# Five tiles of a causal convolution on GpSimd in place of TensorE

**Trace summary.** The page is one execution under the profiler, slowest core; times in us unless marked ns, Lnnn a source line. Parts: engine busy times, 40 slices in busy tenths (PEclk is TensorE's granted clock), DMA queues, the critical chain, the costliest instruction groups (busy, mean ns, idle before and its releaser), DMA issues.

```text
span 1064.8 us, 18097 instructions; the slowest of 8 cores (1052.9 to 1064.8 us)
## 1 busy us (share of the span) xinstructions
PE 934.9 (88%) x5821; PEld 477.6 (45%) x5886; DVE 501.4 (47%) x853; ACT 399.4 (38%) x762; POOL 324.5 (30%) x423
## 2 busy tenths in 40 slices
PE   1288989999989887777888899999999989999997
PEld 1144545455446545444434444444434434444443
DVE  3244266378887679998577422211021621121043
ACT  2255243246537658778577411111021211111021
POOL 6111110101124578896566311120113211220111
PEclk9999999999989999999899999999989999999999
DMA  9944462978930000014633655554537684886402
GB/s 207 209 95 122 41 80 48 167 90 110 126 77 11 2 2 4 3 31 78 134 102 117 80 72 74 72 74 67 79 58 99 156 143 62 112 112 103 70 40 118
DMA packets 103391, 91.71 MB, mean 86 GB/s; under 512 B 21608, under 2 KB 92712, under 8 KB 103176
## 3 DMA queue, kind: packets, MB, share of 16 engines
q0 software_dynamic: 91280, 55.63, 41.0%
q1 hardware_dynamic: 12024, 34.94, 10.3%
HBM read 137.40 MB, written 8.78 MB: 137 GB/s over the span
## 4 chain that ended last, share of the span: by engine, by line
PE 66%; DVE 10%; issue 8%; DMA 8%; ACT 4%; POOL 3%; DVEq 1%; ACTq 0%; POOLq 0%; SPq 0%
PE ps L1173 13%; PE ps L1166 13%; PE ps L1212 10%; PE ps L805 8%; DMA arena<-w_ada 5%; PE ps L832 4%; PE ps L957 4%; PE ps L1228 4%; DVE arena L1583 2%; DVE arena L1803 2%; DMA arena<-w_up 2%; PE ps L892 1%; ACT arena L1373 1%; ACT arena L1445 1%; DVE arena L1745 1%
## 5 line engine op out<-in xcount | busy, mean ns | idle before, releaser
L1173 PE MATMUL ps<-arena 128*128 128x512 bf16 x690 | 166.7, 382 | 3.6 <-DMA arena<-w_up 2.9
L1859 DVE TENSOR_TENSOR arena<-arena,ps 128x512 bf16<-128x512 bf16 x88 | 60.5, 687 | 227.7 <-PE ps L1173 227.7
L1166 PE MATMUL ps<-arena 128*128 128x512 bf16 x690 | 165.1, 379 | 1.8 <-DVE arena L1838 1.0
L1475 ACT ACTIVATE arena<-ps 128x512 bf16<-128x512 f32 x88 | 52.6, 598 | 243.7 <-PE ps L1166 243.7
L805 PE MATMUL ps<-arena 128*128 128x512 bf16 x512 | 123.2, 387 | 3.0 <-DVE arena L1598 2.7
L1212 PE MATMUL ps<-arena 128*128 128x512 bf16 x517 | 117.9, 385 | 4.1 <-DVE arena L1875 2.4
L1173 PEld LDWEIGHTS ps<-arena 128*128 128x128 bf16 x704 | 69.2, 98 | 87.0 <-issue 4.9
L1166 PEld LDWEIGHTS ps<-arena 128*128 128x128 bf16 x704 | 68.8, 98 | 84.2 <-issue 2.3
L1583 DVE SCALAR_TENSOR_TENSOR arena<-arena 128x512 f32<-128x512 bf16 x108 | 81.1, 751 | 11.6 <-DVE arena L1583 0.5
L1212 PEld LDWEIGHTS ps<-arena 128*128 128x128 bf16 x528 | 52.0, 99 | 69.7 <-issue 10.3
L603 POOL DMA_DIRECT2D arena<-w_gate x22 | 20.1, 914 | 200.6 <-PE ps L1173 188.4
(11 more groups left out here) (192 smaller groups left out, 1456.7 us busy)
## 6 DMA issues: line engine op xcount, KB each, us to landing
arena<-x SPq DMA_DIRECT2D x32, 512.0 KB, 4.3
arena<-w_ada POOLq DMA_DIRECT2D x12, 1024.0 KB, 13.8
arena<-w_gate POOLq DMA_DIRECT2D x22, 512.0 KB, 8.2
arena<-w_up POOLq DMA_DIRECT2D x22, 512.0 KB, 10.1
arena<-w_down POOLq DMA_DIRECT2D x44, 256.0 KB, 4.3
out<-arena SPq DMA_DIRECT2D x16, 512.0 KB, 2.6
arena<-w_in POOLq DMA_DIRECT2D x16, 256.0 KB, 6.0
arena<-dftc SPq DMA_DIRECT2D x8, 256.0 KB, 3.9
```

Source lines behind the costliest of these rows:

```text
L1166: ins = pe.matmul(PB(gb), lhsT=wgs[n % 2][:, k, fi * 128:(fi + 1) * 128], rhs=h2T[:, k, tok0:tok0 + 512], start=(k == 0), stop=(k == 7))
L1173: ins = pe.matmul(PB(ub), lhsT=wus[n % 2][:, k, fi * 128:(fi + 1) * 128], rhs=h2T[:, k, tok0:tok0 + 512], start=(k == 0), stop=(k == 7))
L1475: act.activation(out=sg[tg], in_=PB(0 if tg == 0 else 2), func=AF.Silu).then_inc(*sgl.inc(hh, fc, tg))
L1859: dve.tensor_tensor(out=hT[:, fc, tg * 512:(tg + 1) * 512], in0=sg[tg], in1=PB(1 if tg == 0 else 3), op=ALU.mult).then_inc(*hid.inc(hh, fc ...
```

**Starting point.**

| what | value |
| --- | --- |
| median of 3 runs | 1072.06 us (1069.99 to 1101.43) |
| time of the profiled execution | 1066.39 us |
| span of its slowest core (core 4) | 1064.8 us |
| TensorE, matmuls | 934.9 us, 88% |
| VectorE | 501.4 us, 47% |
| ScalarE | 399.4 us, 38% |
| GpSimd | 324.5 us, 30% |
| L832, TensorE convolution, 128x512 | 266 matmuls, 64.5 us |
| L1583, VectorE convolution, 128x512 | 108 operations, 81.1 us |
| loads of w_ada | 12, 1024 KB each, 13.8 us to landing (median) |

**Task.**

```python
def conv_rows(u, w, bias, rows, row_len):
    b, L, ch = u.shape
    half = D_CONV // 2
    up = jnp.pad(u.reshape(b, rows, row_len, ch), ((0, 0), (0, 0), (half, half), (0, 0)))
    out = bias
    for k in range(D_CONV):
        out = out + up[:, :, k:k + row_len, :] * w[:, k]
    return out.reshape(b, L, ch)
...
    p = h @ (w_in if full else w_in[:, XBC_OFF:])
...
    xbc = jax.nn.silu(conv_rows(rest[..., :CONV_DIM], conv_w, conv_b, rows, row_len))
```

**Patch.** Tile g = 1 of the chunks 12, 14, 16, 18 and 20 is convolved by GpSimd: seven products of a shifted view with a column of weights, each (but the first) added to an accumulator in f32. The product and the addition are operations of their own, and two product buffers alternate. ScalarE writes the padded tile into a buffer for GpSimd and reads the accumulator eight items later. In GpSimd's program the tile of the chunk `chunks[p - 2]` stands behind the loads of step p, and ahead of those of step p + 1; that of chunk 20 stands last.

```diff
@@ -208,6 +208,7 @@
         padc = M.alloc([CT + 6], BF16)
         padv = [M.alloc([8, 70], BF16) for _ in range(2)]
         accv = [M.alloc([8, 64], F32) for _ in range(2)]
+        padp = M.alloc([8, 70], BF16)
         junkx = Arena(arena, off_xbcBC, base=off_zcm).alloc([D], BF16)
 
         ME = Arena(arena, off_ctx, base=off_xbcBC)
@@ -219,6 +220,9 @@
         dft = [t.bitcast(BF16).rearrange("p (a b) -> p a b", a=2) for t in xt]
         wz_lo = Arena(arena, off_zcm, base=off_uT).alloc([8, 512], BF16)
 
+        MP = Arena(arena, off_xbcBC, base=off_zcm)
+        accp = MP.alloc([8, 64], F32)
+        prodp = [MP.alloc([8, 64], F32) for _ in range(2)]
         MDt = Arena(arena, off_xbcBC, base=off_zcm + 2048)
         dtl = MDt.alloc([NCH, 24], F32)
         dA = MDt.alloc([NCH, 24], F32)
@@ -316,6 +320,7 @@
         padded = signal("act_pad")
         padz = signal("dve_pads")
         tap = signal("dve_tap")
+        ptap = signal("pool_tap")
         pevac_v = signal("dve_proj_out")
         pevac_a = signal("act_proj_out")
 
@@ -408,8 +413,9 @@
         conv_items = [n for n, (c, g) in enumerate(items) if 8 <= c < 22]
 
         by_dve = [n for n in conv_items if n >= 15 and (items[n][1] == 2 or (items[n][1] == 4 and 14 <= items[n][0] < 21))]
-        by_pe = [n for n in conv_items if n not in by_dve]
-        conv_outs = [[m for m in (n - 1, n - 4) if m >= 15 and m in (by_pe if m == n - 1 else by_dve)] for n in range(len(items) + 4)]
+        by_pool = [n for n in conv_items if n >= 15 and items[n][1] == 1 and items[n][0] in (12, 14, 16, 18, 20)]
+        by_pe = [n for n in conv_items if n not in by_dve and n not in by_pool]
+        conv_outs = [[m for m, by in ((n - 1, by_pe), (n - 4, by_dve), (n - 8, by_pool)) if m >= 15 and m in by] for n in range(len(items) + 4)]
         last_out = items[[m for outs_ in conv_outs for m in outs_][-1]]
 
         late = {n: c - 14 for n, (c, g) in enumerate(items) if c >= 14 and g == 4}
@@ -476,6 +482,24 @@
                 pool.wait_ge(*proj.at(chunks[p - 3], 4))
             pool.dma_start(out=wst[p % 3], in_=win_v[:, :, 128 * c:128 * c + 128]).then_inc(*wst_ld[p % 3].landed(c))
 
+        def pool_conv(pool, c):
+
+            n = items.index((c, 1))
+            w = convw_col[:, c - 8, :]
+            pool.wait_ge(*padded.at(c, 1))
+            if n != by_pool[0]:
+                pool.wait_ge(*pevac_a.at(*items[by_pool[by_pool.index(n) - 1]]))
+            else:
+                pool.wait_ge(*hlT_a.at(1, 1))
+            pool.tensor_scalar(out=accp, in0=padp[:, :, 0:64], scalar1=w[:, 0:1], scalar2=None, op0=ALU.mult).then_inc(*ptap.inc(n, 0))
+            for j in range(1, 7):
+                if j >= 3:
+                    pool.wait_ge(*ptap.at(n, j - 2))
+                pool.tensor_scalar(out=prodp[j % 2], in0=padp[:, :, j:j + 64], scalar1=w[:, j:j + 1], scalar2=None,
+                                   op0=ALU.mult).then_inc(*ptap.inc(n, "product", j))
+                pool.wait_ge(*ptap.at(n, "product", j))
+                pool.tensor_tensor(out=accp, in0=accp, in1=prodp[j % 2], op=ALU.add).then_inc(*ptap.inc(n, j))
+
         def pool_ada_late(pool, q):
             t = q + 4
             if q == 0:
@@ -489,7 +513,7 @@
             for p in range(3):
                 pool_win(pool, p)
             pool_constants(pool)
-            for p in padl:
+            for p in padl + [padp]:
                 pool.memset(p, 0.0)
             pool.memset(padc, 0.0).then_inc(*pads.inc())
             pool.dma_start(out=wdt, in_=win_v[:, :, 2816:2840]).then_inc(*wdt_ld.landed())
@@ -503,8 +527,11 @@
                     pool.dma_start(out=wz_hi, in_=win_v[:, :, 768:1024]).then_inc(*wz_ld.landed("hi"))
                 if p >= 10:
                     pool_ada_late(pool, p - 10)
+                if p in (8, 10, 12, 14):
+                    pool_conv(pool, chunks[p - 2])
             pool_ada_late(pool, 6)
             pool_ada_late(pool, 7)
+            pool_conv(pool, 20)
 
         def pool_xw(pool, cc, d, slot):
 
@@ -1263,6 +1290,10 @@
                 k = by_dve.index(n)
                 act.wait_ge(*(tap.at(by_dve[k - 2], 6) if k >= 2 else padz.at()))
                 dst = padv[k % 2]
+            elif n in by_pool:
+                k = by_pool.index(n)
+                act.wait_ge(*(ptap.at(by_pool[k - 1], 6) if k >= 1 else pads.at()))
+                dst = padp
             else:
                 before = [m for m in by_pe if m < n and (items[m][1] == 0) == (gidx == 0) and (gidx == 0 or m % 2 == pa)]
                 act.wait_ge(*conv.at(*items[before[-1]]))
@@ -1282,6 +1313,9 @@
                 if n in by_dve:
                     act.wait_ge(*tap.at(n, 6))
                     conved = flat(accv[by_dve.index(n) % 2])
+                elif n in by_pool:
+                    act.wait_ge(*ptap.at(n, 6))
+                    conved = flat(accp)
                 else:
                     act.wait_ge(*conv.at(c, gidx))
                     conved = PB(2 + pa)
```

**Effect.** The kernel now needs 3.2% more time.

The changed kernel takes 1105.08 us in the median of 4 runs (1102.72 to 1107.87). Against the kernel before, timed on the same chip, it stands at 1.032 with a 95% interval of 1.027 to 1.037: 3.2% slower. (A few executions in this study ran disturbed, one of the kernel before at 1197.13 us; the ratios and the median spans of cores leave such runs out.) Timed again beside the experiments, the kernel before took 1068.31 us (experiments 1 to 4) and 1068.58 us (experiments 5 and 6).

The account below looks back on a forecast made before the run. The projection stage was taken as bound by TensorE until about 275 us, by VectorE from 278. Removal -4, late loads +4 and VectorE's slowing +3 gave +3 us: 1075 us, range 1066 to 1089.

Parts of the forecast that it names:

- What the removal gives: Projection stage: five convolutions leaving TensorE free 7.7 us, of which 4 us were credited as a gain.
- The length of a GpSimd tile: GpSimd, projection stage: 13 dependent operations per tile, estimated at 11 to 14 us with the gaps.
- The late loads: GpSimd's queue: the w_ada issue of 269.41 us slips to about 275, costing 3 to 4 us.
- The rival I named: Projection stage: a GpSimd tile over 20 us stalls three loads, about 1095 us; 8% for slower by over 2%.
- The slowing of VectorE: Projection stage: some 60 us of GpSimd work beside VectorE's convolutions may slow them, put at 3 us.

Follow-up runs that it names:

- experiments 1 to 4: Kernel before with late loads: 1089.72 us; with GpSimd's work unread: 1097.89; changed kernel with loads between GpSimd's operations: 1106.82; with two-tap GpSimd tiles: 1072.49.
- experiments 5 and 6: Kernel before with unread GpSimd work, products replacing additions: 1082.17 us; changed kernel with the five convolutions left out, nothing in their place: 1067.96 us.

**Why the prediction was wrong.**

It forecast 1075 us, 3 us more; the kernel takes 1105.08 us, 3.2% more. The main cause of the outcome: GpSimd's operations hold up VectorE, which has little slack in this stage (busy for 25.71 of 30 us between 260 and 290 us before). The kernel before with that work laid beside it, unread, and with no more waiting for loads than before (3.8 against 3.9 us), took 1097.89 us, 29.6 us or 2.7% more, and VectorE's multiply-adds rose from 751 to 943 ns. The second cause is that the loads queue behind GpSimd's tiles; it costs 21 us when it stands alone, and 6 to 9 us on top of the first.

- **What the removal gives.** I credited 4 of the 7.7 us taken from TensorE, and this term was too large. With the five convolutions simply left out, the stage ended 2.9 us earlier and the kernel took 1067.96 against 1068.58 us, no measurable gain. I had left out the tile of chunk 20, since VectorE bounds the stage there; that held for more of them: in that kernel's chain VectorE's multiply-adds take over at 265 us, in place of 278 before. Relieving TensorE hands the path to VectorE.
- **The length of a GpSimd tile.** I put it at 11 to 14 us and it takes 20.7 to 22.2. The addition was scaled from an operation of 768 f32 elements in 1.47 us that I read as an addition; it is a product (`pool_hmul`), and its second operand is a column repeated over 64 elements. The addition of two full operands in the same kernel (L564) took 1.81 us for 768, which scales to 1.21 for 512, and 1.26 was measured alone. The product I put at 0.6 to 1.0 us with no row; it takes 1.56 us alone and up to 2.00 beside VectorE.
- **The late loads.** The mechanism was right and its size was not. I saw one load slip by 6 us and cost 3 to 4; in fact the three pairs of loads behind the tiles of chunks 14, 16 and 18 slipped, their w_ada loads by 20, 30 and 33 us, and TensorE waited 25.8 us for w_ada in place of 3.9. The rival I named, a tile of over 20 us and 1095 us, is this one. Alone, delays of that kind in the kernel before cost 21 us (1089.72). In the changed kernel, on top of a slowed VectorE, they cost only 9 us of the stage, which ended at 347.6 us with them and at 338.2 with the loads issued between GpSimd's operations, and 6 us of a core's median span (1096.6 against 1090.5). I read that as two delays that overlap and are paid once; the chain of the changed kernel runs through GpSimd's tiles and the loads behind them from 207 to 288 us, and with the loads moved, operations of VectorE make half of it from 160 to 340 us.
- **The slowing of VectorE.** This is the step that failed most. I put 3 us on it, "with no row to size it", and laid beside the kernel before it is 28 us of the stage (311.4 to 339.4) and 29.6 us of the time. A multiply-add takes 0.75 us alone, 0.99 beside a product and 1.57 when it begins while an addition runs. With the additions replaced by as many products, the cost fell from 29.6 to 13.6 us, so more than half of it lies in their being additions. It is not only the multiply-adds: in the kernel with the unread work the 18 products of VectorE rose from 511 to 876 ns, and the operations that make the diagonal matrices from 289 to 364 ns each.

And the row was there. In the kernel before, VectorE multiplies 768 f32 by a repeated column at L1715, right where GpSimd begins the scan with three operations back to back (duration min/median/max):

```profile
L1715 DVE TENSOR_TENSOR arena<-arena x18: 1197/1200/2212, 312.1 to 367.4; 128x768 f32<-128x768 f32 x18
```

Its first two begin 0.07 to 0.13 us into one of these GpSimd operations and take 2.14 and 2.21 us. The other sixteen begin 1.08 us into one and take 1.20, as here (start us, us, instruction):

```profile
319.04 1.47 POOL L513 TENSOR_TENSOR arena<-arena 128x768 bf16<-128x768 bf16 x1 [2.05 <-PE ps L974]
...
320.12 1.20 DVE L1715 TENSOR_TENSOR arena<-arena 128x768 f32<-128x768 f32 x1
```

Each of them ends 0.81 to 0.82 us after the GpSimd operation that it met, on all eight cores. So not even the 1.20 us is a duration alone, and the trace before showed all along that a GpSimd operation with two inputs holds VectorE to its end.

The Trainium skill, "SBUF — State Buffer", section "Who interferes with whom", says that a VectorE instruction with two SBUF inputs contends with a GpSimd instruction that reads SBUF (the memory on the chip in which all of these tiles lie). The traces agree: the multiply-add has two such inputs, and 1.57 stands against 0.75 us. In its section "SBUF: two separate sides" the same page of the Trainium skill says that whichever starts first has the pair of ports that the two engines share "for the whole instruction". The additions fit that (the 147 multiply-adds that began while one ran all ended about 0.55 us after it), the products do not: a multiply-add that ran wholly beside a product of 1.99 us took 1.00 us. Here the measurement decides.

Of the clock the rows show this much. From 160 to 312 us the granted mean of the slowest core was 0.98 before and 0.90 after. The 8 matmuls that followed a wait of 6.46 us for w_ada took 3.57 us, where 1.67 to 1.73 us is usual: twice as long, at the lower of the two levels, 1.2 in place of 2.4 GHz.

```profile
243.60 3.57 PE L791 MATMUL ps<-arena 128*128 128x512 bf16 x8 [6.46 <-DMA arena<-w_ada]
```

The kernel with late loads alone, with nothing more on GpSimd, has 0.92 in that stretch, so I count this lower clock to what the waits cost.

What stays open is why two of the eight cores of the changed kernel ran at 0.81 between 352 and 450 us once its loads were issued between GpSimd's operations, while the other six had 1.00. In those two it took back the 9 us of the stage, and they set the time: moving the loads won 6 us in a core's median span and nothing in the time of the kernel (1106.82 against 1105.08 us).

**What to carry to other kernels.**

An engine that stands idle is not free: before work is given to GpSimd, look in the trace for a place where it already runs beside VectorE, and compare the longest and the median duration of one VectorE line there (2212 against 1200 ns here), and look whether its ends follow the ends of GpSimd's operations at a fixed distance. Count what stands behind the new work in the same queue, each load with the slack between its landing and its use (here w_ada loads slipped by 20 to 33 us). And when the engine that is relieved shares the stage with a second one that is nearly full, the relief is worth only the distance between the two.

**What was not expected of the hardware.**

- A GpSimd product (512 elements, bf16 in, f32 out, a column as the scalar) is slower than its addition of two f32 operands, 1.56 against 1.26 us alone. It disturbs VectorE less all the same: 0.24 us on a multiply-add against 0.82.
- Which of the two starts first decides: a multiply-add that begins while an addition runs takes 1.57 us, one that begins ahead of it and runs into it takes 0.75.
- The disturbance runs both ways. The product goes from 1.56 to 2.00 us and the addition from 1.26 to 1.50 us when VectorE's multiply-adds run beside them.
- VectorE's own product, 0.48 us alone, took 1.50 us beside an addition of GpSimd, a factor of three.
